# Nine weight-remainder stages of the linear-recurrence group issued from GpSimd instead of VectorE

**Profile.** One profiled execution on the slowest core, in us unless ns is written; L12 is line 12 of the kernel. 1 busy time (PEld: TensorE's weight loads), 2 busy tenths in 40 slices (PEclk: granted clock), 3 DMA queues, 4 the chain that ended last, 5 costly groups with the idle time before them and its releaser, 6 DMA issues. The chain is left out here.

```text
span 1430.1 us, 19238 instructions
## 1 busy us (share of the span) xinstructions
PE 1248.9 (87%) x6615; PEld 1050.9 (73%) x6616; DVE 869.0 (61%) x1300; ACT 599.6 (42%) x889; POOL 105.6 (7%) x133
## 2 busy tenths in 40 slices
PE   5499999987979899898989699936999999999994
PEld 2288989887968688686756478735787888888883
DVE  6746676867445654665745234476885665556883
ACT  5453545462433533444423112205664554444662
POOL 0000000000000000000000100001221221111230
PEclk9799999998989899899655799956999999999997
DMA  8312021202031211120130333245997797777894
GB/s 321 108 34 56 12 63 31 60 1 60 6 112 60 76 32 55 60 104 23 55 115 1 113 124 114 103 181 176 351 369 249 239 304 235 235 235 235 296 335 103
DMA packets 106776, 194.48 MB, mean 136 GB/s; under 512 B 8120, under 2 KB 40912, under 8 KB 106720
## 3 DMA queue, kind: packets, MB, share of 16 engines
q1 hardware_dynamic: 99312, 166.98, 33.5%
q0 software_dynamic: 7408, 26.74, 7.7%
HBM read 171.15 MB, written 22.56 MB: 135 GB/s over the span
## 5 line engine op out<-in xcount | busy, mean ns | idle before, releaser
L202 PE MATMUL ps<-wh,hTh 128*128 128x384 f32 x256 | 93.1, 364 | 27.8 <-DVE ss L1298 16.2
L1796 DVE TENSOR_TENSOR low_d<-raw_d,high_d 128x1024 fp32r<-128x1024 f32 x64 | 74.1, 1220 | 32.4 <-ACT high_d L1791 32.4
L1429 PE MATMUL ps<-kT,qT 66*128 66x512 f32 (+2 forms) x192 | 91.6, 601 | 0.8 <-ACT qT L1238 0.8
L1456 PE MATMUL ps<-raw,pT 128*128 128x64 f32 x576 | 89.8, 317 | 0.0
L203 PE MATMUL ps<-wl,hTh 128*128 128x384 f32 x256 | 88.9, 347 | 0.0
L204 PE MATMUL ps<-wh,hTl 128*128 128x384 f32 x256 | 88.8, 347 | 0.0
L1456 PEld LDWEIGHTS ps<-raw,pT 128*128 128x128 f32 x576 | 88.8, 239 | 0.0
L1796 DVE TENSOR_TENSOR low_g<-raw_g,high_g 128x1024 fp32r<-128x1024 f32 x64 | 74.1, 1220 | 20.2 <-ACT high_g L1791 17.6
L1376 DVE TENSOR_TENSOR ps<-ps,causal 128x128 f32<-128x128 f32 x64 | 19.2, 299 | 104.6 <-PE ps L1429 101.4
L1791 ACT CAST high_d<-raw_d 128x1024 fp32r<-128x1024 f32 x64 | 62.4, 1047 | 46.6 <-DMA raw_d<-in_w_down_dram 45.4
L2211 PE MATMUL ps<-high_d,ah 128*128 128x512 f32 x184 | 75.6, 411 | 5.0 <-DVE low_d L1796 5.0
(11 more groups left out here) (373 smaller groups left out, 3136.1 us busy)
## 6 DMA issues: line engine op xcount, KB each, us to landing
raw_g<-in_w_gate_dram SPq DMA_DIRECT2D x16, 2048.0 KB, 10.6
raw_u<-in_w_up_dram SPq DMA_DIRECT2D x16, 2048.0 KB, 11.7
raw_d<-in_w_down_dram SPq DMA_DIRECT2D x16, 2048.0 KB, 14.8
wada<-in_w_ada_dram SPq DMA_DIRECT2D x10, 2048.0 KB, 17.6
wraw<-in_w_in_dram SPq DMA_DIRECT2D x28, 512.0 KB, 5.4
xt<-in_x_dram SPq DMA_DIRECT2D x4, 1024.0 KB, 8.2
wraw<-in_w_out_dram SPq DMA_DIRECT2D x8, 512.0 KB, 4.1
oxt<-in_x_dram SPq DMA_DIRECT2D x8, 512.0 KB
```

Source lines behind the costliest of these rows:

```text
L202: pe.matmul(out, c["hTh"][:, k, tile], wh, start=(k == 0), stop=False)
L1429: last = pe.matmul(scores(i)[:, n0:n1], qT[:, i * P:(i + 1) * P], kT[:, n0:n1], start=True, stop=True)
L1456: last = pe.matmul(ps[:, 6, i * DH:(i + 1) * DH], pT[:, q % 4, kb % 4], v[:, kb], start=(kb == 0), stop=(kb == i))
L1796: dve.tensor_tensor(chunk(low[part], j), chunk(raw[part], j), chunk(high[part], j).bitcast(F32), ALU.subtract).then_inc(s_lo[part], 1)
```

**Starting point.**

| | before |
|---|---|
| time, median of 3 (us) | 1432.92 (1431.75 to 1434.34) |
| the profiled execution's own time (us) | 1431.75 |
| span of the profile (us) | 1430.1 |
| mean granted TensorE clock | 0.901 |
| TensorE busy | 1248.9 us (87%) |
| VectorE busy | 869.0 us (61%) |
| ScalarE busy | 599.6 us (42%) |
| GpSimd busy | 105.6 us (7%) |

**Task.**

```python
h = rms_norm(x, norm1_g[l]) * (1 + scale1) + shift1
proj = h @ w_in[l]                                   # 1024 x 1024 times 1024 x 3592
aq, ak, av, af, hq, hf, hi, hg = jnp.split(proj, split_at, axis=-1)
...
forget = lb + (1 - lb) * jax.nn.sigmoid(split_heads(hf, HGRN_HEADS).astype(f32))
ho = hgrn2_chunkwise(jax.nn.silu(split_heads(hq, HGRN_HEADS).astype(f32)), 1 - forget,
                     split_heads(hi, HGRN_HEADS).astype(f32), jnp.log(forget))
ho = rms_norm(ho, hgrn_out_g[l].reshape(HGRN_HEADS, 1, HGRN_HEAD_V)) * jax.nn.silu(split_heads(hg, HGRN_HEADS).astype(f32))
```

**Change tried.** The nine calls of `low_stage` in `hgrn` (stages 0 to 8) leave VectorE's program and are issued in the same order by GpSimd. Stage 0 stands behind the two iotas, the others behind the two memsets. The operation, the operands, the semaphores and the stages 9 to 11 (in the attention part, on VectorE) are as they were.

```diff
@@ @block.gpsimd of hgrn
                 pool.iota(ti[:, :], [[1, P]], base=0, channel_multiplier=0).then_inc(s_po, 1)
                 pool.iota(si[:, :], [[0, P]], base=0, channel_multiplier=1).then_inc(s_po, 1)
+                low_stage(pool, c, 0)
                 pool.memset(reset[:, :], 1.0).then_inc(s_po, 1)
                 pool.wait_ge(s_po, 3)
                 pool.memset(reset[:, :].rearrange("p (c t) -> p c t", t=P)[:, :, 0:1], 0.0).then_inc(s_po, 1)
+                for stage in range(1, 2 * GH + 1):
+                    low_stage(pool, c, stage)
@@ @block.vector of hgrn
-                low_stage(dve, c, 0)
                 dve.wait_ge(s_k, 96)
@@ head(h)
                     exponents(3, h)
                     factors(2, h)
-                    low_stage(dve, c, 2 * h + 3 if more else 2 * GH)
@@ head(h)
                         first_buffers(h + 1)
-                        if h < GH - 2:
-                            low_stage(dve, c, 2 * h + 4)
@@ before the first head
-                low_stage(dve, c, 1)
                 bound_t(0)
                 log_f(0)
                 gates(0)
                 running_sums(0)
-                low_stage(dve, c, 2)
                 keys_to_end(0)
```

**Forecast.** The prediction took TensorE to bound this stretch, busy nearly always except for waits on VectorE. Its terms, -4.5 - 2.5 + 1.3 = -5.7 us, gave about 1427.2 us, range 1420 to 1436.

**After the run.** Run time went up by 0.65%.

The changed kernel took 1442.03 us (1440.43 to 1443.21), the kernel before in the same job 1432.8 us: a ratio of 1.0065, 95% interval 1.0049 to 1.0082. It is slower by 9.2 us, where 5.7 us less was forecast. A job is one series of executions, with the kernel before among them. The one trace of before is of its execution of 1431.75 us.

What follows compares the result with a forecast made beforehand.

Steps and rivals of the forecast that it cites:

- the overlap: Stages 0 to 8: GpSimd's subtractions run beside VectorE's work, with no cost to VectorE in the sum.
- slower end: GpSimd and VectorE hinder each other in SBUF, 2 to 3 us per subtraction, about 1440 us; slower had chance 0.15.
- Stage 8: Last head's low parts: GpSimd ends near 330.6 us, cutting TensorE's 6.5 us wait; about 4.5 us back.
- Waits at the ends of heads: TensorE's 6.7 us of waits for VectorE's masks shrink as VectorE loses work; 2.5 us back.
- First half stage: Between normalisation and first projection: 2.5 us on GpSimd instead of 1.2, adding 1.3 us to the path.

**Why the prediction was wrong.**

The step that failed is the overlap. The sum let GpSimd's subtractions run beside VectorE's work at no cost to VectorE; what the two engines do to each other stood in it at nothing, and was named only as a way to a slower end. The runs showed 24.0 us of it.

The main cause of the loss is that GpSimd's subtractions and VectorE's operations with two inputs in SBUF did not run side by side but one after the other. Each GpSimd instruction of 1024 columns, 2.34 us long, pushed back the VectorE operation beside it by up to 2.2 us, where VectorE had done the same subtraction itself in 1.22 us. Over the recurrence part VectorE's other operations grew by 24.0 us, while 22.3 us of subtractions left it. Twelve GpSimd subtractions of 960 columns, which nothing on the path waits for, put beside the unchanged kernel gave a ratio of 1.0064, as large as the change's 1.0065. Holding only the subtractions of stages 4 and 6 until VectorE is idle, on the same engine, gave 0.9950.

The Trainium skill, page "SBUF — State Buffer", section "Who interferes with whom", says that a VectorE instruction with two SBUF inputs contends with a GpSimd instruction that reads SBUF, and that the contention is "an exclusive lock". By that rule, the traces agree: an operation of 0.69 us took 2.78 to 2.90 us where a GpSimd instruction of 2.3 us started just ahead of it, 1.95 us where one was already under way, and 3.44 and 3.90 us beside ones of about 3.3 us, while the operation with one input in PSUM (0.69 us each, two in 1.29 us) was not stretched beside a running GpSimd instruction.

Step by step:

- **Stage 8, forecast 4.5 us back.** GpSimd's cost was sized well: 3.8 us a half was estimated, 7.27 us for both was measured, the wait included. The 6.5 us wait of TensorE for the low parts did go. But the two factor operations of VectorE beside it took 3.44 and 3.90 us in place of 0.69, and TensorE waited 4.1 us for them at the last head's first masks, with the clock at 0.50 behind. The last head became 0.8 us shorter; with stage 8 alone moved, 1.8 us shorter and the whole kernel at 0.9999 of before.
- **Waits at the ends of heads, forecast 2.5 us back.** This term missed by the most, and its sign was wrong. The argument under it, that TensorE's waits shrink when VectorE loses work, was sound and even too small: with the subtractions of stages 2 to 8 left out altogether, heads 0 and 1 were 1.7 and 3.7 us shorter, and the recurrence part 12.0 us. With GpSimd doing the work they were 4.8 and 2.1 us longer, and the stretch ahead of head 0 was 1.9 us longer, since the key operations there grew by 2.0 and 1.0 us.
- **First half stage, forecast 1.3 us on the path.** This held: TensorE's first wait grew by 1.2 us, from 10.2 to 11.4. VectorE's first bound came 2.2 us later, as TensorE was still granted 0.50 between 66 and 68 us, where it had had 1.00. With stage 0 put back alone the recurrence part was 2.4 us earlier at its first head. But in another kernel with stage 0 on GpSimd the first bound came only 0.9 us later than before, so what is above 1.2 us differs between executions and is not shown to be the change's.
- **The slower end, about 1440 us, was what happened**, at 1442.0 us. It was to come if GpSimd and VectorE hindered each other in SBUF, and it came by that. It was given 0.15 as the whole chance of a slower end. It named 2 to 3 us for each of the eighteen subtractions; measured is 24.0 us in all, 1.3 us for each on average, because stages 0, 1 and 3 fell where VectorE was idle; over the other twelve instructions it is 2.0 us each.
- **The clock was not in the sum.** At the end of head 0 a wait of 4.2 us in place of 2.7 was followed by 0.50 until about 189 us, and 2.9 of that head's 4.8 us lie behind the mask. This part varies: in another kernel, unchanged up to there, the same 2.7 us wait was followed by a mean of 0.64, and that head was 2.6 us longer.

What no run isolated: how much of head 1's 2.1 us is the clock, since its clock fell in the kernel before as well; how much of the 2.9 us in head 0 would come without the change in other executions; and stage 2 was not moved by itself.

**What to carry to other kernels.**

Before moving an elementwise operation with two inputs in SBUF from VectorE to GpSimd, look at what VectorE runs in the very stretch where GpSimd will run: if it is two-input work in SBUF, the move costs VectorE GpSimd's time (up to 2.2 us held) in place of its own (1.22 us saved). The move pays where VectorE is waiting for others: four of the eighteen instructions, placed in VectorE's idle stretches of 4.7 us, turned a ratio of 1.0065 into 0.9950. And look at who waits for the held operation: at the starts of heads 1 and 2 operations were held by 1.3 and 2.2 us, and head 2 was no longer for it (66.62 against 66.60 us). Cutting GpSimd's instruction into pieces shortens each hold-up (from 3.2 us to 0.8) but lets VectorE delay GpSimd in turn (7.26 us became 10.38); here the time moved to TensorE's wait for the low parts, and the last head stayed at 66.3 us.

**What was not expected of the hardware.**

- The hold-up works both ways. GpSimd's pair of 1024 columns took 4.68 us alone, 6.79 us beside VectorE's tensor operations and 7.75 us where it started beside a scan of 2.29 us and an operation of 1.22 us followed.
- A VectorE that is relieved on paper can show the same busy time: 869.0 us before, 870.7 us after with 18 instructions fewer. The time held up counts as busy in the trace, so the mean duration of a known operation (690 ns that became 1025) shows it, and the idle columns do not.
- TensorE's clock made small waits large: behind a stall that was 1.5 us longer another 2.9 us were lost at 0.50. It isn't the stall's length alone: the same 2.7 us wait kept 1.00 in one execution and was followed by a mean of 0.64 in another.
